# Evenly spread projection work in the attention slots, a split attention epilogue, deeper gate lookahead and reordered first loads in a hybrid decoder block

**Trace summary.** How to read it: one execution, slowest core, us unless ns; L and a number is a source line. 1 busy time by engine, 2 the same in 40 slices (tenths; PEclk the granted TensorE clock), 3 DMA queues, 4 the chain that set the end, 5 groups by cost and what they waited for, 6 DMA issues and landing times.

```text
span 1209.1 us, 19601 instructions; the slowest of 8 cores (1191.6 to 1209.1 us)
## 1 busy us (share of the span) xinstructions
PE 1036.7 (86%) x6644; PEld 562.2 (46%) x6644; DVE 641.0 (53%) x1298; ACT 394.7 (33%) x675; POOL 360.6 (30%) x417
## 2 busy tenths in 40 slices
PE   0199897978968777786998999999988999999996
PEld 0054453544534433332443444444387844444886
DVE  4484768677686344553555874334334554433335
ACT  1362554544535413242443401111144121111121
POOL 1132647565386330000000911111057221111013
PEclk9999998999989887898999999999999999999998
DMA  8974441612224332226844034767539656659155
GB/s 284 294 157 52 74 106 56 118 53 60 82 56 57 47 44 22 31 43 101 188 44 126 14 36 48 86 76 88 65 49 114 124 105 84 88 70 133 22 77 140
DMA packets 126401, 106.24 MB, mean 88 GB/s; under 512 B 38496, under 2 KB 111456, under 8 KB 126304
## 3 DMA queue, kind: packets, MB, share of 16 engines
q0 software_dynamic: 104832, 48.24, 34.8%
q1 hardware_dynamic: 21472, 56.75, 15.6%
HBM read 140.62 MB, written 8.39 MB: 123 GB/s over the span
## 4 chain that ended last, share of the span: by engine, by line
PE 64%; DVE 10%; DMA 9%; issue 7%; POOL 3%; SPq 3%; ACT 3%; DVEq 0%; POOLq 0%; ACTq 0%
PE ps L674 12%; PE ps L678 12%; PE ps L691 7%; PE ps L467 5%; PE ps L611 4%; PE ps L529 4%; PE ps L474 3%; PE ps L482 3%; DMA mem<-w_ffn_out 3%; PE ps L507 3%; PE ps L422 3%; PE ps L562 2%; PE ps L652 2%; DMA mem<-w_ffn_in 2%; PE ps L627 2%
## 5 line engine op out<-in xcount | busy, mean ns | idle before, releaser
L761 ACT ACTIVATE mem<-ps 128x1024 bf16<-128x1024 f32 (+1 forms) x144 | 140.4, 977 | 154.1 <-PE ps L507 153.6
L674 PE MATMUL ps<-mem 128*128 128x512 bf16 x704 | 167.1, 380 | 4.2 <-DMA mem<-w_ffn_in 4.2
L678 PE MATMUL ps<-mem 128*128 128x512 bf16 x704 | 167.2, 381 | 0.0
L691 PE MATMUL ps<-mem 128*128 128x256 bf16 x1408 | 155.8, 273 | 10.3 <-DMA mem<-w_ffn_out 8.2
L691 PEld LDWEIGHTS ps<-mem 128*128 128x128 bf16 x1408 | 137.1, 98 | 27.6 <-issue 11.9
L1183 DVE SCALAR_TENSOR_TENSOR mem<-mem,ps 128x512 f32<-128x512 f32 x88 | 60.5, 688 | 156.1 <-ACT mem L842 156.1
L842 ACT ACTIVATE mem<-ps 128x512 f32<-128x512 f32 x88 | 52.5, 597 | 271.7 <-PE ps L674 271.7
L529 PE MATMUL ps<-mem 128*128 128x129 bf16 x1088 | 89.4, 227 | 27.8 <-DVE mem L990 23.8
L674 PEld LDWEIGHTS ps<-mem 128*128 128x128 bf16 x704 | 68.8, 98 | 87.8 <-issue 5.9
L678 PEld LDWEIGHTS ps<-mem 128*128 128x128 bf16 x704 | 69.2, 98 | 84.0 <-issue 1.7
L529 PEld LDWEIGHTS ps<-mem 128*128 128x128 bf16 x1088 | 75.5, 101 | 65.0 <-issue 37.2
(11 more groups left out here) (131 smaller groups left out, 1461.2 us busy)
## 6 DMA issues: line engine op xcount, KB each, us to landing
mem<-w_ffn_in POOLq DMA_DIRECT2D x44, 512.0 KB, 9.0
mem<-x SPq DMA_DIRECT2D x32, 512.0 KB, 12.6
mem<-w_adaT SPq DMA_DIRECT2D x32, 512.0 KB, 4.0
mem<-w_ffn_out POOLq DMA_DIRECT2D x8, 1408.0 KB, 17.3
mem<-w_adaT SPq DMA_DIRECT2D x8, 1024.0 KB, 19.9
mem<-w_in POOLq DMA_DIRECT2D x32, 256.0 KB, 7.2
out<-mem SPq DMA_DIRECT2D x64, 128.0 KB, 2.2
mem<-mem SPq DMA_DIRECT2D x128, 32.0 KB, 1.9
```

What stands on the lines that cost most here:

```text
L674: I = e.matmul(bank(ba), lhsT=w[:, kc, fi * 128:(fi + 1) * 128], rhs=H2T[:, kc, sl], start=(kc == 0), stop=(kc == 7))
L678: I = e.matmul(bank(bu), lhsT=w[:, kc, 256 + fi * 128:256 + (fi + 1) * 128], rhs=H2T[:, kc, sl], start=(kc == 0), stop=(kc == 7))
L691: I = e.matmul(bank(b)[:, 0:256], lhsT=ACTT[f][:, t * 128:(t + 1) * 128], rhs=WO[k % 2][:, f, :], start=(f == 0), stop=(f == NF - 1))
L761: e.activation(out=PT[g % 4][:, :, 0:n], in_=two_banks(g)[:, :, 0:n], func=AF.Exp, scale=0.125).then_inc(ac_p.sem, ac_p.up(g))
```

**Timings so far.**

| | value |
|---|---|
| median of 3 runs | 1207.12 us (1205.12 to 1212.46) |
| the profiled execution's own time | 1210.64 us |
| its span, slowest core | 1209.1 us |
| spans of the 8 cores | 1191.6 to 1209.1 us |
| mean granted TensorE clock, by core | 0.962 to 0.968 |
| TensorE matmuls, busy | 1036.7 us (86%) |
| VectorE, ScalarE, GpSimd, busy | 641.0, 394.7, 360.6 us |
| chain that ended last, by engine | TensorE 64%, VectorE 10%, DMA 9%, issue 7%, GpSimd 3%, SyncE queue 3%, ScalarE 3% |

**Computes.**

```python
ada = silu(c) @ w_ada + b_ada                      # sh1, sc1, gt1, sh2, sc2, gt2
h = rmsnorm(x, norm1_g) * (1 + sc1) + sh1
q, k, v, glu, gates = split(h @ w_in)
lam = exp(sum(lq1 * lk1)) - exp(sum(lq2 * lk2)) + 0.2
a = softmax(q1 k1 / 8 + bias) v - lam * softmax(q2 k2 / 8 + bias) v    # causal, per head
a = (rmsnorm(a, attn_sub_g) * 0.8) @ w_o_attn
u = causal_conv(u_lin * sigmoid(u_gate)) + conv_b
cv = silu(layernorm(u)) @ w_o_conv + b_o_conv
x = x + gt1 * ((sigmoid(g_attn) * a + sigmoid(g_conv) * cv) @ w_out)
h2 = rmsnorm(x, norm2_g) * (1 + sc2) + sh2
x = x + gt2 * ((silu(fg) * fu) @ w_ffn_out)        # fg, fu = split(h2 @ w_ffn_in)
out = rmsnorm(x, final_g)
```

**Change tried.** The half units are put one in each of the 144 slots, in a new order over the heads (before, heads 0 to 2 had 40 in 36 slots and head 3 had 24). In the epilogue ScalarE copies both accumulator banks in one instruction (before, ScalarE one and VectorE the other) and takes the squares; GpSimd does the sum and the power; VectorE scales. The tap weights, the conditioning columns, the transposes and the gate weights' loads move to other slots. The gate steps run four ahead instead of two, with three buffers for the gate's tanh and two for the layer norm's second operand. The output projection waits for the merged tokens in quarters. At the start the first four tiles of x and the value weights are loaded first, the bias table and the lambda vectors last, and the work on lambda and on the bias moves behind the norm.

```diff
-def fill_units(h):
-
-
-    u = [('G', h, m, w) for m in range(4) for w in (3, 2)]
-    if h + 1 < NH:
-        u += [('Q', h + 1, w, c) for w in range(2) for c in range(4)]
-    return u + [('C', h, gl) for gl in range(4)]
-
-
 def fill_table():
 
-    at, done = {}, {}
-    for h in range(NH):
-        units = fill_units(h)
-        n = 2 * len(units)
-        for i in range(n):
-            if h + 1 < NH:
-                g = 36 * h + i * 36 // n
-            else:
-                g = 36 * h + (i * 20 // 16 if i < 16 else 28 + i - 16)
-            at.setdefault(g, []).append((units[i // 2], i % 2))
-            if i % 2:
-                done.setdefault(g, []).append(units[i // 2])
-    return at, done
+
+    glu = lambda h: [('G', h, m, w) for m in range(4) for w in (3, 2)]
+    qk = lambda h: [('Q', h, w, c) for w in range(2) for c in range(4)]
+    conv = lambda h: [('C', h, gl) for gl in range(4)]
+    units = (glu(0) + qk(1) + conv(0) + glu(1) + qk(2) + glu(2) + qk(3) + conv(1) + glu(3) + conv(2) + conv(3))
+    assert 2 * len(units) == NS
+    at = {g: [(units[g // 2], g % 2)] for g in range(NS)}
+    return at, {2 * i + 1: [u] for i, u in enumerate(units)}
 
 
 FILL, DONE = fill_table()
-TAIL = {g + 7: k for g, k in CHUNK_END.items()}
-NSLOT = NS + 12
-ADA2 = {4 * i + 3: 16 + i for i in range(32)}
-WB_AT = {36 * h + 2 + 6 * gl: 4 * h + gl for h in range(NH) for gl in range(4)}
+TAIL = {g + 9: k for g, k in CHUNK_END.items()}
+NSLOT = NS + 14
+ADA2 = {36 * (i // 8) + 12 + 3 * (i % 8): 16 + i for i in range(32)}
+WB_AT = {g: i for i, g in enumerate((6, 12, 18, 24, 44, 52, 60, 68, 114, 117, 120, 123, 131, 133, 135, 137))}
...
-                q.wait_ge(po_ant, po_ant.at(k))
+                q.wait_ge(dv_ant, dv_ant.at(k))
...
                 if p == 0:
-                    claim(4, ac_o1, k)
-                    claim(5, dv_o2, k)
+                    claim(4, ac_o, k)
+                    claim(5, ac_o, k)
...
-            gate_a(0)
-            gate_a(1)
+            for it in range(4):
+                gate_a(it)
             for k in late_tails:
...
             for it in range(32):
                 f, m = GA[it]
-                if it + 2 < 32:
-                    gate_a(it + 2)
+                if it + 4 < 32:
...
-                if it == 2:
+                if it == 5:
...
-            gate_c(0)
-            gate_c(1)
+            for it in range(4):
+                gate_c(it)
...
                 f, m = GA[it]
-                if it + 2 < 32:
-                    gate_c(it + 2)
+                if it + 4 < 32:
+                    gate_c(it + 4)
...
             q.wait_ge(d_wout, d_wout.at())
-            q.wait_ge(dv_y, dv_y.at('c', 7, 3))
             for t in range(NT):
+                q.wait_ge(dv_y, dv_y.at('c', 7, t // 4))
...
-            square1(0)
-            square1(1)
-            q.wait_ge(dv_set, dv_set.at('lams'))
-            e.activation(out=lams[:, 2:4], in_=lams[:, 0:2], func=AF.Exp).then_inc(ac_lam.sem, ac_lam.up())
+            for t in range(4):
+                square1(t)
+            for pr in range(8):
+                norm1_ev(pr)
+                if pr < 6:
+                    square1(2 * pr + 4)
+                    square1(2 * pr + 5)
             q.wait_ge(d_bias, d_bias.at())
             q.wait_ge(dv_set, dv_set.at('b31'))
             for h in range(NH):
                 e.activation(out=EB[:, h, :], in_=bias_t[:, h, :], func=AF.Exp,
                              bias=negb31[:, h:h + 1], scale=1.0).then_inc(ac_eb.sem, ac_eb.up(h))
-            square1(2)
-            square1(3)
-            for pr in range(8):
-                if pr < 6:
-                    square1(2 * pr + 4)
-                    square1(2 * pr + 5)
-                norm1_ev(pr)
+            q.wait_ge(dv_set, dv_set.at('lams'))
+            e.activation(out=lams[:, 2:4], in_=lams[:, 0:2], func=AF.Exp).then_inc(ac_lam.sem, ac_lam.up())
 
             for g in range(NSLOT):
                 if g - 3 in CHUNK_END:
                     k = CHUNK_END[g - 3]
                     q.wait_ge(pe_av, pe_av.at(g - 3))
                     if k >= 3:
-                        q.wait_ge(po_ant, po_ant.at(k - 3))
-                    e.copy(out=o1s[k % 3], in_=o_bank(4)).then_inc(ac_o1.sem, ac_o1.up(k))
+                        q.wait_ge(dv_ant, dv_ant.at(k - 3))
+                        q.wait_ge(ac_sq, ac_sq.at(k - 3))
+                    e.copy(out=oS[k % 3], in_=ps[:, 2048:3072].rearrange("p (s c) -> p s c", c=256)[:, :, 0:129]).then_inc(
+                        ac_o.sem, ac_o.up(k))
...
+                if g - 4 in CHUNK_END:
+                    k = CHUNK_END[g - 4]
+                    q.wait_ge(dv_d, dv_d.at(k))
+                    for s_ in range(2):
+                        I = e.activation(out=oS[k % 3][:, 2 + s_, 0:128], in_=oS[k % 3][:, s_, 0:128], func=AF.Square,
+                                         accum_out=epi[k % 3][3][:, s_:s_ + 1])
+                    I.then_inc(ac_sq.sem, ac_sq.up(k))
...
             def ln_act(g):
                 q.wait_ge(dv_ln, dv_ln.at('xn', g))
-                if g:
-                    q.wait_ge(dv_u2, dv_u2.at(g - 1))
+                if g >= 2:
+                    q.wait_ge(dv_u2, dv_u2.at(g - 2))
                 e.activation(out=ln_th[g % 2], in_=ln_xn[g % 2], func=AF.Tanh, bias=lnhalf[:, 16 + g:17 + g],
                              scale=lnhalf[:, g:g + 1])
-                e.activation(out=ln_zp, in_=ln_xn[g % 2], func=AF.Identity, bias=lnhalf[:, 16 + g:17 + g],
+                e.activation(out=ln_zp[g % 2], in_=ln_xn[g % 2], func=AF.Identity, bias=lnhalf[:, 16 + g:17 + g],
                              scale=lnhalf[:, g:g + 1]).then_inc(ac_ln.sem, ac_ln.up(g))
...
             for it in range(32):
                 f, m = GA[it]
                 q.wait_ge(pe_gate, pe_gate.at('ga', f, m))
-                if it >= 2:
-                    q.wait_ge(dv_y, dv_y.at('a', *GA[it - 2]))
-                e.activation(out=ta_ring[it % 2], in_=bank(at_bank('ga', f, m)), func=AF.Tanh,
+                if it >= 3:
+                    q.wait_ge(dv_y, dv_y.at('a', *GA[it - 3]))
...
-                if it == 3:
+                if it == 7:
                     q.wait_ge(dv_ln, dv_ln.at('var'))
...
-                if LN_AT.get(it, 16) < 16:
-                    ln_act(LN_AT[it])
+                if LN_AT.get(it - 1, 16) < 16:
+                    ln_act(LN_AT[it - 1])
...
-
-            q.wait_ge(d_lam, d_lam.at())
-            lam2 = lamr.rearrange("p (a b c) -> p a b c", b=2, c=64)
-            step(e.tensor_tensor(out=lamt.rearrange("p (a c) -> p a c", c=64), in0=lam2[:, :, 0, :],
-                                 in1=lam2[:, :, 1, :], op=ALU.mult))
-            q.wait_ge(dv_step, dv_step.n)
-            e.reduce_sum(out=lams[:, 0:2], in_=lamt.rearrange("p (a c) -> p a c", c=64),
-                         axis=AX.X).then_inc(dv_set.sem, dv_set.up('lams'))
-            norm1_xs(0)
-            norm1_xs(1)
+            for t in range(4):
...
             for pr in range(8):
-                if pr < 7:
-                    norm1_xs(2 * pr + 2)
-                    norm1_xs(2 * pr + 3)
                 norm1_ev(pr)
+                if pr < 6:
+                    norm1_xs(2 * pr + 4)
+                    norm1_xs(2 * pr + 5)
                 if pr >= 1:
                     value_ev(2 * pr - 2)
...
-            def o2_out(k, g):
-                q.wait_ge(pe_av, pe_av.at(g))
-                e.tensor_copy(out=o2s[k % 3], in_=o_bank(5)).then_inc(dv_o2.sem, dv_o2.up(k))
-
             def combine(k):
 
-                o1, o2 = o1s[k % 3], o2s[k % 3]
-                r2, rho, ep, ss, mm, _ = epi[k % 3]
-                q.wait_ge(ac_o1, ac_o1.at(k))
-                q.wait_ge(dv_o2, dv_o2.at(k))
+                o1, o2 = oS[k % 3][:, 0:2, :], oS[k % 3][:, 2:4, :]
+                r2, rho, ep = epi[k % 3][0:3]
...
                     I = e.scalar_tensor_tensor(out=o1[:, s_, 0:128], in0=o2[:, s_, 0:128], scalar=rho[:, s_:s_ + 1],
                                                in1=o1[:, s_, 0:128], op0=ALU.mult, op1=ALU.add)
-                step(I)
-                q.wait_ge(dv_step, dv_step.n)
+                I.then_inc(dv_d.sem, dv_d.up(k))
+
+            def attn_norm(k):
+                q.wait_ge(po_pw, po_pw.at(k))
+                if k >= 3:
+                    q.wait_ge(pe_an, pe_an.at(k - 3))
                 for s_ in range(2):
-                    I = e.scalar_tensor_tensor(out=o2[:, s_, 0:128], in0=o1[:, s_, 0:128], scalar=1.0,
-                                               in1=o1[:, s_, 0:128], op0=ALU.mult, op1=ALU.mult,
-                                               accum_out=ss[:, s_:s_ + 1])
-                step(I)
-                q.wait_ge(dv_step, dv_step.n)
-                e.tensor_tensor(out=mm, in0=ss, in1=ep, op=ALU.add).then_inc(dv_m.sem, dv_m.up(k))
+                    I = e.tensor_scalar(out=ant[k % 3][:, s_, :], in0=oS[k % 3][:, s_, 0:128],
```

(177 more changed lines are left out.)

1 line of the change is left out of this document (removed).

**Effect.** Run time went up by 3.6%.

The changed kernel takes about 1251.6 us (1251.2 and 1252.0), against 1207.6 us before: a ratio of 1.036, 95% interval 1.030 to 1.042. Every time and ratio here leaves out the runs in which the cores of one die or of both ran at a lower clock, with which the changed kernel's median would be 1299.9 us. The change made the kernel slower by about 44 us.

The account below looks back on a forecast made before the run. TensorE was taken to carry nearly all of the path (64% of the chain), with gains from removed idle time: 6 + 25 - 7 + 14 + 2 = 40 us, so 1167 us, 1143 to 1190 in 8 of 10 cases.

Parts of the forecast that it names:

- The gates: Gate stages: TensorE waits 17.3 us for ScalarE's tanh; four steps of lookahead and a looser layer norm gain 14 us.
- The start: Start of the kernel: value matmuls begin earlier with bias and lambda last, modulation vector 2 to 4 us later; net about 6 us.
- The attention: Attention: copying the second bank on ScalarE and equal slots cut the waits for weighted values and filler; 25 us gained.
- GpSimd's backlog at the end: End of attention: GpSimd's queued tap products and convolution sums delay the last chunks' power, and VectorE waits; about 7 us lost.
- The output projection: Output projection: its finer wait gives 2 us.
- The way to the other side that was named: Attention: ScalarE, GpSimd and VectorE stall in a ring, 1.5 us at 32 chunks plus 30 us backlog: 1225 us; slower 0.07.

**Why the prediction was wrong.**

The forecast was 1167 us (1143 to 1190); the kernel took about 1251.6 us, against 1207.6 before. The cause of the outcome is the lookahead of four steps on one ring of 8 PSUM banks: each gate step writes two products, a gate product and a second one with w_o_attn or w_o_conv, to two of 8 banks that are given out in turn. With the lookahead put back to two in both gate stages and everything else as changed, the kernel takes 1153.9 us instead of about 1251.6. By stage, on the mean of the eight cores, the attention gates fall from 153.8 to 97.0 us and the convolution gates from 133.4 to 96.0: together 94.2 us, all of the difference between the two mean spans (1242.0 and 1147.9 us). The rest of the change gains 51.7 us of mean span (1199.6 to 1147.9), so the 42.4 us that the mean span grew are 94 lost less 52 gained.

- **The gates, the step that failed.** The prediction took 17.3 us of waits for ScalarE's tanh in the attention gates, assumed that running further ahead would remove most of them, and booked 14 us of gain for the gates. It had no term for the bank that a product further ahead has to take. Two banks go to a step, so 8 banks reach back four steps of issue, and lookahead and slack share them: two ahead leaves two steps of slack, four ahead leaves none. In the convolution gates TensorE then waits in most of the 32 steps for a tanh that stands on ScalarE behind the copy of the second product of the step before: 24 waits, 35.1 us, steps of 4.16 us instead of 2.59. That it is the ring and not the lookahead is shown by keeping four steps and dividing the banks 6 and 2 (5 and 3 in the attention gates): the steps are 2.59 us again and the kernel takes 1154.8 us. That it needs no other part of the change is shown by the kernel before with four steps ahead in the convolution gates alone: 1245.9 us in one run.
- **The attention gates lose more by it.** The sums of the layer norm and the gate vectors draw from the same ring and shift it. Worked out from the program's order, the product with w_o_attn takes, in six of the steps 10 to 18, the bank of the next step's gate product, whose tanh stands on ScalarE behind a layer norm step that waits for VectorE. How much of the loss this shift makes was not measured apart. The timeline of the changed kernel shows the loop:

```profile
472.30 1.03 PE L569 MATMUL ps<-mem 128*128 128x512 bf16 x4
473.16 1.89 PE L540 MATMUL ps<-mem 128*128 128x512 bf16 x8
473.43 0.69 DVE L1097 SCALAR_TENSOR_TENSOR mem<-mem,ps 128x512 bf16<-128x512 f32 x1 [4.37 <-PE ps L569]
...
475.42 0.68 DVE L1055 TENSOR_TENSOR mem<-mem 128x512 f32<-128x512 f32 x1
476.21 0.69 DVE L1057 TENSOR_TENSOR mem<-mem 128x512 f32<-128x512 f32 x1
...
477.60 0.81 ACT L753 ACTIVATE mem<-mem 128x512 f32<-128x512 f32 x1 [10.85 <-DVE mem L1065]
478.32 0.80 ACT L755 ACTIVATE mem<-mem 128x512 f32<-128x512 f32 x1
479.02 0.57 ACT L763 ACTIVATE mem<-ps 128x512 f32<-128x512 f32 x1
479.74 1.87 PE L569 MATMUL ps<-mem 128*128 128x512 bf16 x4 [4.69 <-ACT mem L763]
```

  TensorE's product (L569), VectorE's merge (L1097) and layer norm (L1055, L1057), ScalarE's two layer norm operations (L753, L755) and the tanh (L763) run one after the other, and TensorE stands still for 4.69 us. The four matmuls behind the wait take 1.87 us where such four took 1.03 before it: the slower clock is paid on top (granted from 479.74 to 481.61 us: 0.50 of full speed, the 1.2 GHz level; from 473.16 to 475.00 us: 1.00, the 2.4 GHz level). In the whole stage the waits for this tanh come to 22.0 us before gate products, 21.7 before products with w_o_attn and 2.7 before a gate vector.
- **What the gate term would have been.** With two steps ahead the attention gates take 97.0 us against 136.3 before the change, a gain of 39.3 us, where the prediction had 14 for both stages. The waits for the tanh (22 us before) are gone, and the granted clock in the stage is 0.98 instead of 0.88 (means over the cores). Which of the looser layer norm, the third tanh buffer and the later sums does it was not separated. The convolution gates lose 7.8 us of it (88.2 to 96.0): the attention gates now end so early that TensorE waits 10.4 us for the normed convolution tokens, 3.7 before (means over the cores).
- **The start.** Forecast 6 us, measured 2.5 us earlier at the first scores. The delay of the modulation vector was put at 2 to 4 us and is nearly 7 (ready at about 50.5 us instead of 43.8 on the slowest cores), with four tiles of x and the value weights ahead of the conditioning weights. The value matmuls begin 5.0 us earlier on the mean, and half of that is lost again before the first scores: on the slowest core TensorE now waits 0.7 and 1.7 us for VectorE's share of the normed tiles, where it had no such wait before.
- **The attention.** Forecast 25 us less 7 for GpSimd's backlog at the end, 18 in all; measured 14.4. The mechanism held: on the mean of the cores the weighted values wait 8.1 us instead of 27.7, no longer for VectorE's copy of the second accumulator bank. What the term left out are the transposes that end the epilogues: they wait 11.4 us inside this stage instead of 3.4, of which 8.0 are for VectorE to empty a bank and 3.4 for its scaling. GpSimd's backlog showed as well, but small: on the slowest core the last transpose inside the slots waits 3.2 us and the last weighted values 1.65 us, and the transpose behind them is covered by the gate products.
- **The output projection.** Forecast 2 us, measured 3.9: the gap of 3.8 us before it is closed.
- **The way to the other side that was named** (ScalarE's squares, GpSimd's power and VectorE's scaling waiting for each other in order, 1225 us) did not come: attention became faster. Its own figures, 32 stalls of 1.5 us and 30 us at the end against gains of 47 us, add up to 1238 us and not to 1225. The time did end on that side, by another way, the bank ring, which the prediction had no term for.

The Trainium skill, page "Trainium Kernel Development and Optimization", section "Best Practices", says that consistent bubbles can mean that SBUF or PSUM ran out. The trace agrees: the bubble of 1.4 to 1.7 us in 24 convolution gate steps goes when the same 8 banks are divided in another way, so it was a bank free at the right moment that was lacking, and not the number of banks.

**What to carry to other kernels.**

Before a lookahead is lengthened, write down for each product whose buffer it takes and what must have happened before that buffer is free; with one shared ring, every step of lookahead is a step taken from the slack (the steps that the engine emptying a buffer may lag behind). If the products have different lifetimes, give each its own ring: here 6 and 2 banks carry four steps of lookahead that a common ring of 8 does not, although two steps on the common ring were as fast (1153.9 against 1154.8 us). And when a change has many parts, time its stages apart: 52 us of gain lay hidden here under 94 us of loss.

**What the runs showed that was not expected.**

A wait costs more than its length where TensorE falls to its lower clock. The attention gates lost 56.8 us to the lookahead, against two steps ahead: 41 us of them are more idle time, and 16 us are the same matmuls in flight for longer (107 us instead of 91, means over the cores). The stage on the slowest core of each run, four steps ahead and then two (stretch, its length, busy time and count of TensorE, weight loads, VectorE, ScalarE and GpSimd, granted clock, DMA share, GB/s):

```profile
407.12:561.41 154.29, 107.22 (x415) 47.29 (x420) 63.84 (x113) 44.24 (x71) 14.35 (x15) 0.85 0.24 32
```

```profile
406.03:503.52 97.49, 90.94 (x423) 42.38 (x422) 62.34 (x113) 44.34 (x71) 13.97 (x15) 0.98 0.36 48
```

In the convolution gates, where the waits are 1.4 to 1.7 us in each step, the granted clock from 600 to 700 us is 1.00, the matmuls keep their full rate (8 in 1.89 us) and the loss of 37.4 us is about the 35.1 us of waits.
